# Reordered input chunks and a new placing of the score steps in an eight-core decoder trunk

### What is the reference?

```python
def hybrid_layer(x, p_i, w_in, b_in, w_out, sinks, w_pool, pool_scale, w_ple, w_gate_ple,
                 ln_gain, ln_bias, bias_hqk, valid):
    h = jnp.einsum('bsd,dc->bsc', x, w_in) + b_in
    q, k, v, g_attn, u_pool, g_pool = jnp.split(h, SPLIT_POINTS, axis=-1)
    a = banded_sink_attention(q, k, v, sinks, bias_hqk, valid) * jax.nn.silu(g_attn)
    b = multiscale_pool(u_pool, w_pool, pool_scale) * jax.nn.silu(g_pool)
    mix = jnp.einsum('bsc,cd->bsd', jnp.concatenate([a, b], axis=-1), w_out)
    ple = jax.nn.sigmoid(jnp.einsum('bsd,de->bse', x, w_gate_ple)) * jnp.einsum('bsp,pd->bsd', p_i, w_ple)
    return layer_norm(DEEPNORM_ALPHA * x + mix + ple, ln_gain, ln_bias)
```

### What was edited?

In the first pass the key and query chunks are multiplied together as each pair of rows of x arrives, and their weights and the value chunk's are fetched ahead of x; the value chunk follows. The fetches after x wait for the sixth x transfer. In every group of six slots the order is now ga, u or gp, q, g, u or gp, g. The pooling maps move with it. The score steps are placed by a new formula: up to two in a slot, the last in slot 46. VectorE waits for map 5 before it pools chunk 6.

```diff
--- before.py
+++ after.py
@@ -123,29 +123,27 @@
         self.key0 = 0 if half == "A" else 1
         self.edge = 128 * (4 - self.b0) if half == "A" else None
         self.subs = [(j, i) for j in range(8) for i in range(self.nb)]
-        seq = [("k", 0), ("v", 0), ("q", 0)]
+        seq = [("k", 0), ("q", 0), ("v", 0)] if (l, half) == (0, "A") else [("k", 0), ("v", 0), ("q", 0)]
         for j in range(8):
             a = "u" if j % 2 == 0 else "gp"
             ab = (j, j + 1) if j % 2 == 0 else (j - 1, j)
-            seq += [(a, ab[0]), ("ga", j), ("g", 2 * j), (a, ab[1])]
+            seq += [("ga", j), (a, ab[0])]
             seq += [("q", j + 1)] if j < 7 else []
-            seq += [("g", 2 * j + 1)]
+            seq += [("g", 2 * j), (a, ab[1]), ("g", 2 * j + 1)]
         self.slots = [Slot(*k) for k in seq]
         last = len(seq) - 1
         for s in self.slots:
-            if s.kind == "ga" and s.idx in (1, 3, 5):
-                s.map.append(s.idx - 1)
             if s.kind == "q" and s.idx in (2, 4, 6):
+                s.map.append(s.idx - 2)
+            if s.kind == "ga" and s.idx in (2, 4, 6):
                 s.map.append(s.idx - 1)
         self.slots[-1].map = [6, 7]
         self.late = []
-        lowest = [3 + max(6 * j - 1, 0) for j, _ in self.subs]
-        latest = [last - 1] * len(self.subs)
-        for n in reversed(range(len(self.subs) - 1)):
-            latest[n] = max(latest[n + 1] - 1, lowest[n])
-        at = 2
-        for n, low in enumerate(lowest):
-            at = min(max(at + 1, low, 3 + n * 45 // (len(self.subs) - 1)), latest[n])
+        at = 3
+        for n, (j, _) in enumerate(self.subs):
+            at = max(at, 6 * j, 3 + n * 43 // (len(self.subs) - 1))
+            if len(self.slots[at].score) == 2:
+                at += 1
             self.slots[at].score.append(n)
             self.slots[min(at + 2, last)].turn.append(n)
             (self.slots[at + 3].value if at + 3 <= last else self.late).append(n)
@@ -447,11 +445,26 @@
             if key[1] == "k" and no[p] >= 2:
                 pe.wait_ge(*xh_out[p, DC - 1])
             for dc in range(DC):
-                if key[1] == "k" and no[p] < 2 and dc % 2 == 0:
+                if key[1] == "k" and no[p] == 1 and dc % 2 == 0:
                     pe.wait_ge(*xh_in[p, dc // 2].nth(1))
                 for c, d in splits(b - a):
                     mm = pe.matmul(out[:, c:d], lhsT=W[:, dc, :], rhs=xh(p, dc, a + c, a + d), start=(dc == 0), stop=(dc == DC - 1))
             mm.then_inc(*chunk_mm.up(key))
+
+        def first_chunks(p, keys):
+
+            for key in keys:
+                free_bank(key)
+            for dc in range(DC):
+                if dc % 2 == 0:
+                    pe.wait_ge(*xh_in[p, dc // 2].nth(1))
+                for key in keys:
+                    W = weights(key)
+                    a = 0 if key[1] == "k" else p.hal
+                    for c, d in splits(p.wide - a):
+                        mm = pe.matmul(bank(key)[:, c:d], lhsT=W[:, dc, :], rhs=xh(p, dc, a + c, a + d), start=(dc == 0), stop=(dc == DC - 1))
+                    if dc == DC - 1:
+                        mm.then_inc(*chunk_mm.up(key))
 
         def v_chunk(p):
             key = (p, "v", 0)
@@ -580,11 +593,14 @@
                 mm = pe.matmul(bank(key)[:, a:b], lhsT=ONEF, rhs=diag_tile(q, k)[:, a:b], start=True, stop=True)
             mm.then_inc(*spread_mm.up(key[:2]))
 
-        pe.wait_ge(*init["ident"])
         for p in passes:
             q = prev(p)
             for s in p.slots:
-                if s.kind == "v":
+                if p is first and s.idx == 0 and s.kind in ("k", "q"):
+                    if s.kind == "q":
+                        first_chunks(p, [(p, "k", 0), (p, "q", 0)])
+                        pe.wait_ge(*init["ident"])
+                elif s.kind == "v":
                     if q is not None:
                         stats(q, DC - 1)
                     v_chunk(p)
@@ -755,6 +771,8 @@
 
             if h == 0:
                 pooled.clear()
+                if j == 6:
+                    dve.wait_ge(*map_mm[p, 5])
                 dve.wait_ge(*u_out[p, j])
                 if p.half == "A":
                     dve.tensor_scalar(out=u[:, p.edge:p.edge + 16], in0=u[:, p.edge:p.edge + 16], scalar1=FLAG[:, 0:1], scalar2=None,
@@ -903,7 +921,7 @@
                     gate(p, "gp", s.idx)
                 elif s.kind == "g":
                     residual(p, s.idx)
-                if p is first and s.kind == "q" and s.idx == 0:
+                if p is first and s.kind == "v":
                     dve.wait_ge(*table_in.nth(2))
                     dve.scalar_tensor_tensor(out=ET, in0=ET, scalar=8.0, in1=PR[:, 0, 0, :].unsqueeze(1).broadcast_to([128, 16, 256]), op0=ALU.mult,
                                              op1=ALU.add).then_inc(*table.up("et"))
@@ -989,9 +1007,10 @@
                         pool.wait_ge(*map_mm[passes[(n - 1) // 4], 2 * ((n - 1) % 4) + 1])
                     pool.dma_start(out=WP, in_=wP_d[p.l, s.idx // 2]).then_inc(*wp_in.up())
                 load(key)
-                if p is first and s.kind == "k":
+                if p is first and s.kind == "v":
                     for k in range(8):
                         x_copy(p, k)
+                    pool.wait_ge(*xh_in[p, 5].nth(1))
                 if p is first and s.kind == "u" and s.idx == 0:
                     pool.dma_start(out=ET.rearrange("p a b -> p (a b)"), in_=bias_d).then_inc(*table_in.up())
                     pool.dma_start(out=PR[:, 0, 0, :], in_=mask_d).then_inc(*table_in.up())
```

### Where does the old version spend its time?

How to read it: one execution, slowest core, us unless ns; L and a number is a source line. 1 busy time by engine, 2 the same in 40 slices (tenths; PEclk the granted TensorE clock), 3 DMA queues, 4 the chain that set the end, 5 groups by cost and what they waited for, 6 DMA issues and landing times.

```text
span 2743.1 us, 59076 instructions; the slowest of 8 cores (2735.0 to 2743.1 us)
## 1 busy us (share of the span) xinstructions
PE 2613.4 (95%) x20001; PEld 1472.2 (54%) x20360; DVE 1535.8 (56%) x4489; ACT 1137.4 (41%) x2441; POOL 382.7 (14%) x718
## 2 busy tenths in 40 slices
PE   5999999999999999999999999999999999999994
PEld 3555556555565555655555444455555555555552
DVE  1556621556565566645556566645565567655645
ACT  0444422444444444534445344534444444444444
POOL 1111111111111111111111111111111221111110
PEclk9999999999999999999999999999999999999997
DMA  9666567767576665676656877776666999966664
GB/s 167 117 113 113 84 121 116 130 120 124 93 118 109 106 104 96 112 119 101 107 97 108 135 128 129 129 119 107 105 104 98 154 167 158 155 101 106 107 120 120
DMA packets 115875, 323.62 MB, mean 118 GB/s; under 512 B 12544, under 2 KB 41600, under 8 KB 115456
## 3 DMA queue, kind: packets, MB, share of 16 engines
q0 software_dynamic: 105888, 299.35, 66.8%
q1 hardware_dynamic: 9696, 20.47, 2.4%
HBM read 610.69 MB, written 8.39 MB: 226 GB/s over the span
## 4 chain that ended last, share of the span: by engine, by line
PE 92%; issue 3%; DVE 2%; DMA 2%; ACT 1%; POOL 0%; DVEq 0%; ACTq 0%; POOLq 0%
PE psum L453 59%; PE psum L486 18%; PE psum L545 3%; PE psum L499 3%; PE psum L561 2%; PE psum L531 2%; DMA arena<-mask 2%; PE psum L463 1%; PE psum L514 1%; PE psum L571 1%; PE psum L580 1%; DVE arena L865 1%; DVE arena L869 0%; ACT arena L641 0%; DVE arena L859 0%
## 5 line engine op out<-in xcount | busy, mean ns | idle before, releaser
L453 PE MATMUL psum<-arena 128*128 128x512 bf16 (+5 forms) x10863 | 1677.7, 309 | 55.8 <-DVE arena L878 18.6
L453 PEld LDWEIGHTS psum<-arena 128*128 128x128 bf16 x11120 | 898.5, 98 | 744.4 <-issue 64.0
L803 DVE CUSTOM_DVE_ANT_0 arena<-psum,arena 128x256 f32<-128x256 f32 x608 | 270.8, 482 | 520.8 <-PE psum L531 520.4
L486 PE MATMUL psum<-arena 128*128 128x512 bf16 (+3 forms) x3498 | 544.9, 310 | 13.2 <-DVE arena L823 5.3
L486 PEld LDWEIGHTS psum<-arena 128*128 128x128 bf16 x3584 | 291.7, 98 | 228.8 <-issue 16.2
L694 ACT ACTIVATE arena<-arena 128x257 f32<-128x257 f32 x608 | 302.0, 500 | 27.7 <-DVE arena L803 25.0
L964 POOL DMA_DIRECT2D arena<-wA x272 | 144.4, 532 | 1142.4 <-PE psum L453 935.9
L630 ACT ACTIVATE arena<-psum,arena 128x640 f32<-128x640 f32 (+3 forms) x128 | 98.1, 767 | 343.3 <-PE psum L453 343.3
L949 DVE SCALAR_TENSOR_TENSOR arena<-psum,arena 128x640 f32<-128x640 f32 (+3 forms) x128 | 101.2, 791 | 231.6 <-PE psum L486 231.0
L641 ACT ACTIVATE arena<-psum 128x640 f32<-128x640 f32 (+3 forms) x128 | 86.6, 677 | 344.9 <-PE psum L453 344.9
L815 DVE TENSOR_SCALAR arena<-arena 128x256 bf16<-128x256 f32 x608 | 187.5, 351 | 61.6 <-DVE arena L810 53.5
(11 more groups left out here) (67 smaller groups left out, 1901.9 us busy)
## 6 DMA issues: line engine op xcount, KB each, us to landing
arena<-wA POOLq DMA_DIRECT2D x272, 512.0 KB, 5.3
arena<-wG POOLq DMA_DIRECT2D x128, 512.0 KB, 5.3
arena<-wO POOLq DMA_DIRECT2D x128, 512.0 KB, 5.4
arena<-wE POOLq DMA_DIRECT2D x128, 64.0 KB, 5.1
arena<-xT SPq DMA_DIRECT2D x4, 1536.0 KB, 12.7
arena<-xT SPq DMA_DIRECT2D x4, 1280.0 KB, 9.7
outT<-arena SPq DMA_DIRECT2D x16, 320.0 KB, 2.2
arena<-wP POOLq DMA_DIRECT2D x32, 128.0 KB, 5.8
```

What stands on the lines that cost most here:

```text
L453: mm = pe.matmul(out[:, c:d], lhsT=W[:, dc, :], rhs=xh(p, dc, a + c, a + d), start=(dc == 0), stop=(dc == DC - 1))
L486: mm = pe.matmul(out[:, a:b], lhsT=W[:, c, :], rhs=ab(p, c)[:, a:b], start=(k == 0), stop=(k == DC - 1))
L803: dve.tensor_tensor_reduce(out=SC[:, k, hd, 0:256], in0=score_bank[:, hd, 0:256], in1=pair[:, hd, :], scale=-0.125, scalar=SINK[:, p.l, j, ...
```

### How long did it take before?

| | |
|---|---|
| three runs | 2740.99, 2868.95, 3079.38 us |
| the profiled execution, its own time | 2744.68 us |
| its span (slowest of 8 cores; others from 2735.0) | 2743.1 us |
| TensorE matmul busy | 2613.4 us, 95% |
| VectorE busy | 1535.8 us, 56% |
| ScalarE busy | 1137.4 us, 41% |
| granted TensorE clock, mean of the core | 0.990 |
| TensorE busy in the first 20 us, and in 20 to 40 | 1.43 us, 12.86 us |

### What happened to the run time?

New time over old: 1.0131, so slower.

The changed kernel takes 2779.31 us (median of 17 runs, 2776.4 to 3108.24) where the kernel before took 2741.91 (17 runs): the ratio is 1.0131, 95% interval 1.0108 to 1.0154. It is slower by 1.3%, and outside the forecast range of 2738 to 2775 us. Runs with cores at a lower granted clock are left out of the ratios and of all medians given from here on, which makes these two 2778.5 and 2741.2 us.

A forecast was written before the change was run, and what follows sets the result against it. TensorE, 95% busy, was taken to bound the kernel, so only its idle time could move. Start +1, pairs less the output wait +8 and gate waits +12 made +21 us on 2741, taken as +16: 2757 us, range 2738 to 2775.

The forecast's parts named there:

- the price of a value pair behind an attention gate: Seven pairs at their own attention-gate chunk: second value step waits about 2.5 us, 1.7 more than counted; +12 us.
- some may be hidden: Whole kernel: the terms together give +21 us on 2741; as some may be hidden, +16 is taken: 2757 us.
- Key and query side by side gain nothing: Start: query work is hidden, but two 1 MB weight loads ahead of x delay it by as much; +1 us.
- The number of pairs: Score placing: ten slots with two score steps, six at slot 42, four more in first pass; pairs of all three kinds.
- 1.2, 1.05 and 0.84 us for a score, turn and value pair: Wait of a pair's second member; 8 x 1.2 + 2 x 1.05 + 2 x 0.84 - 5.3 = +8 us.
- The wait in the first output chunk: First output chunk: the 5.3 us wait for the last value steps goes.
- The rival named in the forecast: VectorE, blocked behind each pair, holds later chunks' banks: some 6 us more for each of ten, about 2820 us; chance 0.02.

### Why was the prediction too low though its mechanism held?

The main cause of the measured outcome is the new placing formula. Each attention step is a score step in one slot, its turn two slots later and its value step one slot after that. The formula lets two score steps share a slot, with their turns and value steps behind them: ten pairs of each kind, where before there were two score pairs and eight pairs of each other kind. TensorE, in order and with one PSUM bank for each kind, stands still between the two members of a pair until VectorE or ScalarE has read the first. These waits, with that of the first output chunks, rose from 24.7 to 52.0 us. With the old placing put back in the otherwise changed kernel, the time was 2744.7 us, ratio to before 1.0008, where the change as a whole gave 1.0131.

The forecast was 16 us more than 2741, in a range up to 2775, and 2778.5 was measured. Three steps of it failed: the price of a value pair behind an attention gate (6.3 us short), the clock after a wait (nothing put down, up to 6.8 us), and the 5 us taken off because "some may be hidden". Any one of them put right would have moved the range over the measured time.

Point by point:

- *Key and query side by side gain nothing, since two weight loads delay x by as much: +1 us.* Right in kind. The last pair of rows of x was multiplied at 41.03 us (forecast: near 41.8) instead of 35.78, the first three chunks ended at 53.0 us instead of 53.1, and with the old start put back in the changed kernel the ratio was 1.0149 (1.0119 to 1.0178) beside 1.0131 (1.0108 to 1.0154): nothing to tell apart, perhaps 2 to 5 us in the new start's favour.
- *The number of pairs, and 1.2, 1.05 and 0.84 us for a score, turn and value pair.* The counts were exact: ten waits of each kind. Turns cost 10.3 us for 10.5 expected. Score pairs cost 15.4 for 13.9 (ten at 1.2 and 1.9 more for the first): the first one waited 4.65 us instead of 3.08 for the bias table.
- *The wait in the first output chunk, 5.3 us, goes.* It did.
- *Seven value pairs that stand behind their own gate wait about 2.5 us, 1.7 more than counted.* The right step, under-sized. The pairs behind an attention gate were eight, not seven, and waited 2.79 us (five times), 2.90, 2.89 and 3.62; a ninth, behind a residual step, 2.12. All ten make 26.3 us, where the forecast had 7 x 2.5 + 3 x 0.84 = 20.0: 6.3 us missing. The reason given was half of it. The forecast counted only pairs whose value needs the gate of that slot. But VectorE does the work of a slot in a fixed order, so any value step in a slot with an attention gate is read behind it: when VectorE read one such step ahead of a gate that it doesn't need, its wait fell from 2.90 to 0.62 us.
- *Nothing was put down for the clock.* This term was missing. Seven of the nine value waits of 2.1 us and more were followed by half clock, for 3.4 us or twice that; the changed kernel's trace has ten units of 3.4 us instead of six, an estimated 6.8 us, of which 4.4 show as longer busy time. With the value steps of the five-block pairs put into slots of their own, 13.9 us of waits went, and 21 us of time.
- *"Some may be hidden, so I take +16."* A sum of 21 us was cut to 16, and the runs showed nothing hidden: with at most one score step in a slot of the five-block passes, 24.4 us of waits and four such dips of the clock (6.8) went, and the time fell by 31.7 us. Of the 37.2 us measured (2778.5 against 2741.2), 16 had been forecast, 5 were cut away, 6.3 were the value pairs, 6.8 by estimate the clock, 1.5 the first score pair. That leaves 1.6 us, or 2.6 as the 1 us for the start didn't come; what they are is open.

The rival named in the forecast, VectorE blocked until later chunks' banks are held, did not appear: behind the start, the input chunks' matmuls waited for VectorE 1.9 us in all, 2.1 before, and with the pairs gone from five passes the time fell by no more than their own waits and dips.

What the change was worth without its flaw was seen too. The earlier end of the steps takes the wait out of each pass's first output chunk. With no pairs in the five-block passes and the old placing in the first, the kernel took 2729.3 us, ratio 0.9958 (0.9940 to 0.9976), and the seven later passes 2230.9 us instead of 2250.2. The five turn and value pairs that these passes had before went too (5 x (0.89 + 0.63) = 7.6 us), and three dips at the ends of passes (by estimate 5.1 us).

### What carries over to other kernels?

Where one engine is busy 95% of the time, as TensorE was here, expect every short wait that a schedule adds between two dependent steps to go into the time whole, as these did; count them from the schedule and don't discount the sum without naming what hides them. Price each wait by what the reading engine has to do first in its own order in that place, not by what the data need, and two equal steps with one buffer between them by a full round trip (0.6 to 1.2 us here with nothing else in front). A formula that spaces work evenly should be looked at for the places where it rounds two items into one slot: here the same change with eight of its ten such slots spread out took 2729.3 us instead of 2778.5.

### What did the runs show of the hardware?

TensorE's clock fell to its lower level (granted 0.50, 1.2 GHz) after single waits as short as 2.07 us with the engine otherwise busy at full clock (344 us, before), and stayed there 3.4 us. It isn't certain: in the trace after, waits of 2.07 us (at 149), 2.89 (at 320) and 2.79 (at 1436) were followed by no dip, and in the trace before a dip at 736 us followed waits of only 0.63, 0.97 and 0.48 us within 3 us of each other. Those at 1432 and 2064 us also stand behind such small waits at the end of a pass, which the change took away.

At the start, the key's 512-column matmuls took 614 ns each in the kernel before (mean of 16), and 380 ns in the later chunks, while the granted clock was shown as 1.00 throughout; with key and query side by side they took 378 ns from the third pair of rows on. Matmuls of the same shape inside the later dips, shown at 0.50, took 630 to 634 ns (235 to 240 and 365 to 369 us in the trace after). So the 1.00 shown for the first 38 us may well be wrong, and the key chunk have run at the lower level; no run settles it. The faster matmuls saved nothing there, as both kernels waited for x.
